# A hybrid encoder layer on eight cores: a deeper convolution pipeline with the memory's keys and values in it, and six later stages merged into one

## The chip, the cores and the metric

One Trainium2 chip, all eight of its cores. Each core runs the same program on one of eight batch entries, with no traffic between cores. The metric is the device time of the slowest core in microseconds (us). Each core has TensorE (PE in the profile; its weight loads are PEld), VectorE (DVE), ScalarE (ACT), GpSimd (POOL) and SyncE (SP, which here only issues DMAs).

## The reference

One encoder layer on 2048 tokens of width 1024 per core, with 256 memory tokens:

```python
h = _rms_norm(x, g_mix_pre[l])
proj = h @ w_in[l]
aq, ak, av, dqkv, dgate, dalpha, dbeta = jnp.split(proj, IN_SPLITS, axis=-1)
...
attn_o = _window_attention(aq, ak, av, attn_sink[l]).astype(x.dtype)
dn_o = _gated_deltanet(dqkv, dgate, dalpha, dbeta, conv_w[l], a_log[l], dt_bias[l],
                       g_dn_out[l]).astype(x.dtype)
mix = jnp.concatenate([attn_o, dn_o], axis=-1) @ w_out[l]
x = x + _rms_norm(mix, g_mix_post[l])
c = _memory_cross_attention(_rms_norm(x, g_cross_pre[l]), _rms_norm(mem, g_mem[l]),
                            w_cq[l], w_ckv[l], w_co[l])
x = x + _rms_norm(c, g_cross_post[l])
f = _swiglu(_rms_norm(x, g_ffn_pre[l]), w_gate_up[l], w_down[l])
x = x + _rms_norm(f, g_ffn_post[l])
```

`_gated_deltanet` runs a five-tap convolution with silu over 12 channel groups of 128 (four heads each of q, k and v), normalises q and k, and then a chunked delta rule in two directions. `_memory_cross_attention` has four heads of 256: softmax over the 256 memory tokens, with queries from the sequence and keys and values from the normed memory.

## The kernel before

The program is written out by hand for each engine (`tensor_program`, `scalar_program`, `vector_program`, `gpsimd_program`, `sync_program`), with a semaphore wait ahead of each dependent instruction. Every engine runs its list in order. All of SBUF is one tensor, `arena`, in which names are allocated and released; PSUM is eight banks of 512 f32 columns, `bank(i)`, or four pairs, `pbig`. The tokens are 16 tiles of 128 (index t) or four slices of 512 (index n4).

The work is cut into stages (`PHASES`, line 321). `begin(e, name)` lets an engine into a stage only when TensorE, ScalarE, VectorE and GpSimd have all finished the one before, so nothing overlaps across a boundary but DMAs issued earlier. In order:

- `norm_a`, `rope_t`, `proj`: RMS norm of x, rotary tables, input projection of queries, keys, values, gates.
- `attn`: window attention. ScalarE, then VectorE, prepare the sink logits (loaded at L1531) before TensorE's first score (L482).
- `conv`: `pe_conv` (L720) goes through the channel groups m = 0..11. Per group TensorE does four projections of 512 tokens (L731, 8 matmuls each), then the tail of group m-1 (`conv_tail`: norm matmuls L755 for q and k, transposes L767 for k and v), then the convolution (L741, five matmuls per 512 tokens with diagonal weights). ScalarE copies each projection into a padded buffer (L1069), takes Ln and Exp of the norm (L1051, L1053, one factor buffer per group parity), applies silu (L1082) and copies the transposes (L1058). VectorE multiplies by the factor (L1213). GpSimd builds the diagonal weights (L1415) and squares a whole group (L1428). Items take PSUM banks in the order of the list `CONV`, and an item waits until the one eight places earlier has been read.
- `dnp`: decay tables: some twenty small VectorE instructions (L1219 to L1253) with ScalarE's Exp and Ln between them, two rounds of small matmuls, then six writes to DRAM and nine reads back in another layout by SyncE (L1540 to L1546). GpSimd clears the buffers of the recurrence (L1433, L1436) and copies one table (L1434).
- `dn`: the recurrence, 32 units (16 chunks of 128 tokens, two directions). `beats` gives unit n its step r at beat 4n + r, the newest unit first. Step 0 makes the decay matrix (L827, L1099), step 1 its second exponential (L837, L1104) and GpSimd's products with it (L1499); steps 3 to 10 invert a matrix (L851, L855, L1108, L1345); steps 11 to 14 advance the state; units 16 to 31 add the gated output norm. At the end of its list GpSimd loads the output weights (L1443, L1444).
- `oproj`, `norm_b`, `norm_c`, `cproj`, `cross`, `co`, `norm_d`: output projection, with squared sum, root, scaling and residual add per tile (`act_ep`, `dve_ep`, `pool_ep`); norm of x1; norm of the two memory tiles; projections of memory keys (L570), values (L578) and queries (L587); cross-attention (L601, L610, L616); its output projection; norm for the feed-forward part. Each stage runs over all 16 tiles before the next begins.
- `ffn`: two halves of 1024 tokens; for 22 column tiles the gate and up matmuls (L654) with weights double-buffered by GpSimd's queue (L1482), then the down projection (L669 through `pe_pair`) with `wd`, loaded during `co` (L1471).

GpSimd's queue carries all weight loads, which convert f32 to bf16 on the way; SyncE's queue carries x, gains, constants and the output.

## Time and profile before

| | us |
|---|---|
| median of three runs | 1764.8 |
| profiled execution | 1765.93 |
| its span, slowest core (core 0) | 1764.4 |
| spans of the eight cores | 1751.9 to 1764.4 |
| busy on core 0: TensorE / ScalarE / VectorE / GpSimd | 1325.5 / 685.5 / 548.6 / 542.3 |
| mean granted TensorE clock, core 0 | 0.880 |

Times are from one profiled execution, counted from its first instruction on the core that took longest. The granted clock is a share of full speed: 1.00 is 2.4 GHz and 0.50 is 1.2 GHz. In a timeline row, "x32" merges 32 instructions, and the bracket gives the engine's idle time before it and what ended that. The names `arena` and `pb` stand for any SBUF and PSUM operand.

### The profile page before, as it was taken

The numbers are of one execution on the slowest core, as the hardware profiler recorded it, in microseconds if no ns is written. First come the engines' busy times: TensorE is split into PE (matmuls) and PEld (weight loads), VectorE is DVE, ScalarE is ACT, GpSimd is POOL, SyncE is SP. The second block draws the span as 40 slices with busy tenths as digits, with TensorE's granted clock in tenths as the row PEclk, the third lists the DMA queues.
The fourth block names the chain that finished last, engine by engine and source line by source line (L and its number), as shares of the span: only waits on it lengthen the run. The fifth ranks groups of instructions, "written<-read, shape, count | busy, mean of one in ns | idle before, by whom it ended". The sixth has DMA issues, their size and how long they took to land.

```text
span 1764.4 us, 24347 instructions; the slowest of 8 cores (1751.9 to 1764.4 us)
## 1 busy us (share of the span) xinstructions
PE 1325.5 (75%) x8195; PEld 674.7 (38%) x8195; DVE 548.6 (31%) x904; ACT 685.5 (39%) x1280; POOL 542.3 (31%) x433
## 2 busy tenths in 40 slices
PE   1248767678657659988739349887599999799997
PEld 1123331123223338876614224333344444344443
DVE  2453110001110148888714611343512111111111
ACT  3310035546655439988713611543511111111111
POOL 0013245543221238899816100035000012100012
PEclk9999785569787869999969579999599999899999
DMA  7300230000100000000044360353144411344301
GB/s 168 126 0 7 37 48 0 1 1 8 17 1 0 1 10 3 2 2 3 2 108 143 61 116 16 48 91 65 36 72 74 82 31 53 73 82 73 60 36 60
DMA packets 37812, 80.25 MB, mean 45 GB/s; under 512 B 5018, under 2 KB 20646, under 8 KB 37566
## 3 DMA queue, kind: packets, MB, share of 16 engines
q0 software_dynamic: 26928, 46.44, 16.7%
q1 hardware_dynamic: 10766, 32.27, 5.5%
q8 instruction: 71, 1.16, 0.3%
q14 instruction: 47, 0.39, 0.1%
HBM read 116.54 MB, written 8.59 MB: 71 GB/s over the span
## 4 chain that ended last, share of the span: by engine, by line
PE 59%; ACT 11%; DMA 9%; issue 7%; POOL 6%; DVE 6%; SPq 0%; ACTq 0%; POOLq 0%; DVEq 0%
PE pb L654 17%; PE pb L669 15%; PE pb L462 4%; PE pb L731 4%; PE pb L587 3%; PE pb L741 3%; DMA arena<-x 2%; ACT arena L360 2%; PE pb L475 2%; ACT arena L951 2%; PE pb L851 2%; DMA arena<-w_gu 2%; DVE arena L380 1%; DMA arena<-w_out 1%; POOL arena L1499 1%
## 5 line engine op out<-in xcount | busy, mean ns | idle before, releaser
L654 PE MATMUL pb<-arena 128*128 128x512 bf16 x1408 | 309.7, 383 | 23.9 <-DMA arena<-w_gu 23.7
L669 PE MATMUL pb<-arena 128*128 128x512 bf16 x1216 | 268.1, 384 | 28.2 <-DMA arena<-w_out 21.9
L654 PEld LDWEIGHTS pb<-arena 128*128 128x128 bf16 x1408 | 138.1, 99 | 195.2 <-issue 34.4
L669 PEld LDWEIGHTS pb<-arena 128*128 128x128 bf16 x1216 | 119.8, 99 | 176.2 <-issue 36.6
L424 POOL TENSOR_TENSOR arena<-arena 128x1024 f32<-128x1024 f32 x48 | 112.6, 2347 | 227.1 <-DVE arena L420 227.1
L1312 DVE TENSOR_TENSOR arena<-pb,arena 128x512 bf16<-128x512 f32 x88 | 56.8, 686 | 277.1 <-ACT arena L1038 276.9
L1038 ACT ACTIVATE arena<-pb 128x512 bf16<-128x512 f32 x88 | 47.8, 594 | 244.9 <-PE pb L654 244.8
L395 PE MATMUL pb<-arena 128*128 128x128 bf16 x400 | 50.6, 306 | 117.7 <-DVE arena L380 117.7
L410 ACT ACTIVATE arena<-pb 128x1024 f32<-128x1024 f32 x48 | 49.2, 1024 | 227.6 <-PE pb L669 227.6
L1108 ACT CAST arena<-pb 128x512 bf16<-128x512 f32 x224 | 124.4, 602 | 15.5 <-PE pb L855 12.0
L1482 POOL DMA_DIRECT2D arena<-w_gu x44 | 23.4, 532 | 313.3 <-PE pb L654 277.6
L462 PE MATMUL pb<-arena 128*128 128x512 bf16 x320 | 73.8, 395 | 49.8 <-ACTq L926 37.3
L851 PE MATMUL pb<-arena 128*128 128x128 bf16 x896 | 87.0, 220 | 21.2 <-DVE arena L1345 16.5
L731 PE MATMUL pb<-arena 128*128 128x512 bf16 x384 | 86.3, 384 | 6.4 <-POOL arena L1409 6.4
L395 PEld LDWEIGHTS pb<-arena 128*128 128x128 bf16 x400 | 38.7, 138 | 129.8 <-issue 129.8
L1345 DVE TENSOR_TENSOR arena<-pb,arena 128x256 bf16<-128x256 f32 x192 | 78.8, 420 | 23.2 <-PE pb L851 21.6
L1499 POOL TENSOR_TENSOR arena<-arena 128x512 bf16<-128x512 bf16 x64 | 78.7, 1251 | 19.2 <-ACT arena L1104 18.7
L1404 POOL TENSOR_TENSOR arena<-arena 128x512 bf16<-128x512 bf16 x60 | 67.1, 1150 | 55.9 <-ACT arena L951 55.9
L418 DVE RECIPROCAL arena<-arena 128x1 f32<-128x1 f32 x48 | 7.9, 164 | 230.2 <-ACT arena L412 230.2
L1382 POOL TENSOR_TENSOR arena<-arena 128x512 bf16<-128x512 f32 x20 | 25.3, 1265 | 169.4 <-DVE arena L1186 169.4
L855 PE MATMUL pb<-arena 128*128 128x128 bf16 x768 | 75.2, 221 | 0.0
L851 PEld LDWEIGHTS pb<-arena 128*128 128x128 bf16 x896 | 58.0, 97 | 37.2 <-issue 34.2
(197 smaller groups left out, 2125.2 us busy)
## 6 DMA issues: line engine op xcount, KB each, us to landing
arena<-w_gu POOLq DMA_DIRECT2D x44, 512.0 KB, 5.5
arena<-x SPq DMA_DIRECT2D x32, 512.0 KB, 3.6
out<-arena SPq DMA_DIRECT2D x16, 512.0 KB, 2.6
arena<-w_inr POOLq DMA_DIRECT2D x6, 1024.0 KB, 15.0
arena<-w_dn POOLq DMA_DIRECT2D x3, 1536.0 KB, 25.4
arena<-w_ckv POOLq DMA_DIRECT2D x4, 1024.0 KB, 11.8
arena<-w_cq POOLq DMA_DIRECT2D x2, 1024.0 KB, 10.2
arena<-w_co POOLq DMA_DIRECT2D x2, 1024.0 KB, 12.1
```

Of the source, the lines that this page charges most:

```text
L395: i = pe.transpose(out=bankb(t % 8)[:, c, :], in_=hb[t % 3][:, c * 128:(c + 1) * 128], identity=identb)
L424: pool.tensor_tensor(out=xout, in0=tmp, in1=xin, op=ALU.add).then_inc(ep_ad, 1)
L462: ins = pe.matmul(out=bank(b_), lhsT=w_[:, c, c_], rhs=hT[:, c, CS[n4]], start=c == 0, stop=c == 7)
L654: ins = pe.matmul(out=bank(B + 2 * a_ + nn), lhsT=w_[:, c, a_, :], rhs=h3T[:, c, CS[tg * 2 + nn]], start=c == 0, stop=c == 7)
L669: ins = pe.matmul(out=p2[:, CS[hf]], lhsT=lhs(c), rhs=w_[:, c, CS[hf]], start=c == 0, stop=c == nk - 1)
L731: ins = pe.matmul(out=bank(CBANK[x]), lhsT=w_[:, c, h * 128:(h + 1) * 128], rhs=hT[:, c, CS[n4]], start=c == 0, stop=c == 7)
L851: ins = pe.matmul(out=bz(n)[:, 128 * h:128 * h + 128], lhsT=Y[:, h, :], rhs=V[:, h, :], start=False, stop=True, skip_group_check=True)
L855: ins = pe.matmul(out=by(n)[:, 128 * h:128 * h + 128], lhsT=V[:, h, :], rhs=Y[:, h, :], start=False, stop=True, skip_group_check=True)
L1108: act.copy(out=Yb[n % 3][k % 2].rearrange("p h i -> p (h i)"), in_=by(n)).then_inc(l_c, 1)
L1345: dve.tensor_tensor(out=joined(Vb[:, 7 * d_ + k, :, :], d_, k), in0=joined(heads(bz(n)), d_, k), in1=bc(joined(lmask(d_, k), d_, k).unsque ...
L1404: pool.tensor_tensor(out=P, in0=P, in1=bc(mm_.unsqueeze(1), [128, 4, 128]), op=ALU.mult).then_inc(at_m, 1)
L1499: ins = pool.tensor_tensor(out=kqg[n % 4][:, :, a_, :], in0=kqT[:, :, t, a_, :], in1=heads(eg[n % 2]), op=ALU.mult)
```

## The change

The stages become `norm_a, rope_t, proj, mem, attn, conv, dnp, dn, mid, ffn`.

**Stage `mem`**, new between projection and attention, holds the computations of `dnp` and the norm of the memory tiles. Of `dnp` only GpSimd's clears stay in their place. SyncE loads the memory tiles, their gain and the decay parameters at the head of `proj`; the round trip through DRAM is issued at the head of `attn`, ahead of the sink logits.

```diff
-            begin(sp, "attn")
-            sp.dma_start(out=sk_f, in_=sink_d).then_inc(d_snk, 16)
...
+            begin(sp, "attn")
             sp.wait_ge(dp_a, 6)
             for w_ in range(6):
                 sp.dma_start(out=scr[w_], in_=gTs[:, w_, :]).then_inc(d_scr, 16)
...
+            sp.dma_start(out=sk_f, in_=sink_d).then_inc(d_snk, 16)
+            begin(sp, "conv")
...
             begin(pool, "dnp")
             pool.memset(Vb, 0.0).then_inc(s_z, 1)
-            pool.tensor_copy(out=Ltab[0:96], in_=bc(cbd[0:96, 20, 0:32].unsqueeze(2), [96, 32, 128])).then_inc(s_z, 1)
             for d_ in range(2):
                 pool.memset(Sb[d_][0], 0.0).then_inc(s_z, 1)
```

**Convolution.** The transposes of group m-2 instead of m-1 follow the norm of m-1; eight key items and four value items of the memory are put into the list; VectorE, not ScalarE, copies projections and transposes; the factor has a buffer per 512 tokens in turn; GpSimd squares 512 tokens at a time; the convolution waits for two copied projections, not four.

```diff
+        KV = {1: (0, 1), 2: (2, 3), 3: (4, 5), 4: (6, 7), 5: (8,), 6: (9,), 7: (10,), 8: (11,)}
         CONV = []
-        for m in range(13):
+        for m in range(14):
             if m < 12:
                 CONV += [("mm", m, n4) for n4 in range(4)]
-            if m >= 1 and (m - 1) // 4 < 2:
+            CONV += [("kv", m, i) for i in KV.get(m, ())]
+            if 1 <= m <= 8:
                 CONV += [("nm", m - 1, n4) for n4 in range(4)]
-            if m >= 1 and (m - 1) // 4 >= 1:
-                CONV += [("tr", m - 1, half) for half in range(2)]
+            if m >= 6:
+                CONV += [("tr", m - 2, half) for half in range(2)]
...
+                        if i < 8:
+                            ins = pe.matmul(out=bank(CBANK[x])[:, 0:256], lhsT=wsm[q4][:, c, TS[i % 4]], rhs=memT[:, c, :], start=c == 0, stop=c == 7)
+                        else:
+                            ins = pe.matmul(out=bank(CBANK[x]), lhsT=memT[:, c, TS[i % 2]], rhs=wsm[q4][:, c, :], start=c == 0, stop=c == 7)
...
+                        act.activation(out=rtmp[n4 % 2], in_=bank(CBANK[("nm", m - 1, n4)]), func=AF.Ln, bias=EPS).then_inc(cv_l, 1)
...
+                    for n4 in range(4):
+                        dve.wait_ge(cv_mm, 4 * m + n4 + 1)
+                        dve.tensor_copy(out=xbp[m % 2][:, 2 + n4 * 512:2 + (n4 + 1) * 512], in_=bank(CBANK[("mm", m, n4)])).then_inc(cv_x, 1)
...
+                    for n4 in range(4):
+                        pool.wait_ge(cv_s, 4 * m + n4 + 1)
+                        pool.tensor_tensor(out=sqb[m % 2][:, CS[n4]], in0=prb[m % 2][:, CS[n4]], in1=prb[m % 2][:, CS[n4]], op=ALU.mult).then_inc(cv_sq, 1)
```

**Recurrence.** The second exponential and GpSimd's products with it move from step 1 to step 5, `kqg` has three buffers, not four, and `kgb`, `gib` move from step 9 to 10. The output weights are loaded at step 6 of the last unit:

```diff
+            elif n == NU - 1 and r == 6:
+
+                pool.wait_ge(e_gm, NU)
+                pool.wait_ge(e_kq, NU)
+                for q in range(2):
+                    pool.dma_start(out=wo[q * 64:(q + 1) * 64, 0:4, :], in_=w_out[q * 256:(q + 1) * 256, :].rearrange("(j d) n -> d j n", d=64)).then_inc(d_wo, 16)
```

**Stage `mid`** takes the place of `oproj` to `norm_d`: a pipeline of 32 beats. `on(g, k)` is true while 0 <= g-k < 16: step k of tile or item g-k. An item is one head on 512 tokens. TensorE's order within a beat: output projection of cross-attention (13), transposes for the feed-forward part (15), first half of the queries (6), transposes of the probabilities (9), second half of the queries (6), values (9), transposes for the queries (2), scores (8), output projection of the mixer (0). Scores now have tokens in partitions and the softmax subtracts a row maximum. Waits and bodies are cut here:

```diff
+        def act_mid(act):
+            for g in range(MB):
+                if on(g, 9):
...
+                    act.mul(out=nb, in_=mx, mul=-1.0 / 16).then_inc(m_nb, 1)
...
+                    for i in range(4):
+                        ins = act.activation(out=Pb[u % 2][:, i, :], in_=pbig[2][:, 256 * i:256 * i + 256], func=AF.Exp, scale=1.0 / 16, bias=small[:, 40 + 4 * (u % 2) + i:41 + 4 * (u % 2) + i], accum_out=small[:, 48 + 4 * (u % 2) + i:49 + 4 * (u % 2) + i])
...
+                    act_rms(act, pbig[pair_o(t)][:], 2 * (t % 4), m_a1, t)
...
+                    act_rms(act, pbig[pair_c(t)][:], 16 + 2 * (t % 4), m_a2, t)
...
+                    act.copy(out=qcb[u % 4][:, 0, :], in_=bank(6)).then_inc(m_qa, 1)
...
+                    act.wait_ge(m_x1, t + 1)
+                    act_rms(act, x1[:, t, :], 8 + 2 * (t % 4), m_n1, t)
...
+                    act.copy(out=mixT[:, 2 * (u % 4):2 * (u % 4) + 2, CS[u // 4]], in_=pbig[2][:].rearrange("p (a n) -> p a n", a=2)).then_inc(m_oc, 1)
...
+                    act.wait_ge(m_x2, t + 1)
+                    act_rms(act, x1[:, t, :], 24 + 2 * (t % 4), m_n2, t)
```

`act_rms` is a Square with accumulation over 1024 columns, then Ln and Exp of the sum. VectorE's order in a beat: row maximum (9); reciprocals and four divisions of probabilities (9); scaling of the first projection (1); copy of turned tiles (15); scaling of the second (13); copy of turned probabilities (9); copy of the second query half (6); copy of turned tiles (2); scaling of x1 for the queries (1) and for the feed-forward part (13). GpSimd adds the two residuals (1, 13) and issues the weight loads: queries at beat 2, cross output at 5 and 7, down weights at 17 and 22, the first two gate/up tiles at 26. Scores and cross-attention's outputs share the banks of `pbig[2]`:

```diff
+                if on(g, 8):
+                    u = g - 8
...
+                    if u:
+                        pe.wait_ge(m_oc, u)
...
+                    for i in range(4):
+                        for dc in range(2):
+                            ins = pe.matmul(out=pbig[2][:, 256 * i:256 * i + 256], lhsT=qcb[u % 4][:, dc, TS[i]], rhs=kcT[:, 2 * (u % 4) + dc, :], start=dc == 0, stop=dc == 1)
```

**Feed-forward.** Its first two gate/up tiles are in SBUF when it begins; the last six of the 22 row blocks of the down weights are loaded at its start, ahead of the third tile:

```diff
             begin(pool, "ffn")
+            pool.dma_start(out=wd[2], in_=wdv[:, 16:22, :]).then_inc(d_wd, 16)
             for tg in range(2):
                 for i in range(NFF):
                     m = NFF * tg + i
-                    if m >= 2:
-                        pool.wait_ge(f_gu, m - 1)
+                    if m < 2:
+                        continue
+                    pool.wait_ge(f_gu, m - 1)
                     pool.dma_start(out=wg[i % 2].rearrange("p c a n -> p (c a n)"), in_=w_gu[i]).then_inc(d_w0 if i % 2 == 0 else d_w1, 16)
```

## Rows read from the trace of the kernel before

**Rows 1.** Stage table: stretch, busy us and instructions per engine, clock, DMA share, GB/s
```profile
244.90:376.90 132.00, 85.10 (x340) 16.48 (x340) 14.38 (x21) 66.66 (x126) 68.93 (x62) 0.56 0.11 17
376.90:606.50 229.60, 166.24 (x784) 76.67 (x784) 22.16 (x32) 129.27 (x193) 48.54 (x24) 0.85 0.03 5
606.50:636.90 30.40, 2.33 (x15) 1.52 (x15) 11.17 (x19) 3.74 (x7) 9.88 (x4) 0.50 0.07 15
890.00:913.00 23.00, 0.59 (x5) 0.39 (x6) 0.10 (x1) 0.59 (x1) 0.82 (x2) 0.50 0.90 205
913.00:1263.60 350.60, 260.94 (x1296) 127.38 (x1296) 138.74 (x201) 152.61 (x306) 85.35 (x44) 0.84 0.35 68
1263.60:1271.30 7.70, 0.00 (x0) 0.00 (x0) 0.00 (x0) 0.00 (x0) 1.14 (x2) 0.50 0.84 175
```

**Rows 2.** Two stretches of the recurrence, columns as in rows 1
```profile
704.00:720.00 16.00, 15.23 (x214) 12.59 (x212) 13.22 (x28) 15.19 (x31) 13.09 (x12) 1.00 0.01 4
800.00:816.00 16.00, 13.59 (x190) 11.18 (x187) 13.80 (x26) 13.77 (x30) 15.79 (x14) 1.00 0.01 3
```

**Rows 3.** Timeline of the convolution, one block and a half: start, us, instruction, idle before
```profile
427.00 7.07 PE L731 MATMUL pb<-arena 128*128 128x512 bf16 x32
...
436.32 1.02 PE L755 MATMUL pb<-arena 128*128 128x512 bf16 x4 [2.25 <-POOL arena L1428]
...
437.18 4.49 PE L741 MATMUL pb<-arena 128*128 128x512 bf16 x20
...
442.54 0.60 ACT L1051 ACTIVATE arena<-pb 128x512 f32<-128x512 f32 x1 [0.89 <-DVE arena L1213]
...
446.08 1.28 ACT L1082 ACT_TABLE_LOAD   x1
...
449.65 3.59 POOL L1428 TENSOR_TENSOR arena<-arena 128x2048 bf16<-128x2048 bf16 x1 [11.53 <-ACT arena L1082]
...
453.49 1.86 PE L755 MATMUL pb<-arena 128*128 128x512 bf16 x4 [4.92 <-POOL arena L1428]
```

**Rows 4.** By line: form, count, busy us, mean ns of one, idle before
```profile
L1281 DVE CAST arena<-pb 128x512 bf16<-128x512 f32 x16 | 11.1, 692 | 52.0 <-PE pb L587 52.0
L1499 POOL TENSOR_TENSOR arena<-arena 128x512 bf16<-128x512 bf16 x64 | 78.7, 1251 | 19.2 <-ACT arena L1104 18.7 <-issue 0.3
L360 ACT ACTIVATE arena<-arena 128x1024 bf16<-128x1024 f32 x50 | 52.6, 1052 | 43.1 <-DMA arena<-x 27.2 <-DMA arena<-mem 7.2 <-POOLq L1452 4.3
L380 DVE SCALAR_TENSOR_TENSOR arena<-arena 128x1024 bf16<-128x1024 f32 x50 | 64.2, 1284 | 5.5 <-DVE arena L376 0.4
L384 DVE COPY arena<-pb 128x1024 bf16<-128x1024 bf16 x25 | 17.1, 684 | 3.7 <-PE pb L395 3.7
L992 ACT CAST arena<-pb 128x256 bf16<-128x256 f32 x8 | 3.0, 373 | 7.6 <-PE pb L570 7.6
```

**Rows 5.** Timeline of the decay tables (`dnp`), 606.5 to 636.9
```profile
605.84 6.07 POOL L1433 MEMSET arena<- 128x7168 bf16 x1 [27.14 <-ACTq L1085]
...
609.35 2.65 DVE L1220 TENSOR_SCALAR arena<-arena 128x128 f32<-128x128 f32 x1
...
626.73 2.71 SPq L1540 DMA_DIRECT2D scr<-arena  x6
...
633.35 1.00 SPq L1546 DMA_DIRECT2D arena<-scr  x3
```

**Rows 6.** Timeline of the output projection: one tile's root, scaling and add
```profile
925.25 1.02 ACT L410 ACTIVATE arena<-pb 128x1024 f32<-128x1024 f32 x1 [2.04 <-PE pb L669]
...
926.46 0.20 ACT L412 ACTIVATE arena<-arena 128x1 f32<-128x1 f32 x1
...
927.03 1.28 DVE L420 SCALAR_TENSOR_TENSOR arena<-pb,arena 128x1024 f32<-128x1024 f32 x1
928.46 2.35 POOL L424 TENSOR_TENSOR arena<-arena 128x1024 f32<-128x1024 f32 x1 [0.95 <-DVE arena L420]
```

**Rows 7.** TensorE's clock after the two gaps of rows 3, in two stretches
```profile
453.40:461.50 8.10, 8.01 (x25) 3.13 (x26) 1.54 (x3) 4.96 (x7) 1.06 (x1) 0.66 0.00 0
436.30:448.60 12.30, 12.26 (x56) 5.42 (x56) 2.77 (x4) 8.70 (x13) 1.82 (x2) 1.00 0.55 87
```

964 lines of the change are left out of this document (493 added, 471 removed).

## The prediction, made before the changed kernel was run

> **What bounds the kernel now.** I read the stage table first, then the order of work in time inside the stages that the change touches, then the durations by line.
>
> The stage table [rows 1] is to be read for the share of TensorE's busy time and its granted clock. TensorE waits for something in every stage that the change rewrites: 166 us of 229.6 busy in the convolution at a mean clock of 0.85, 2 us of 30.4 in the decay-table stage behind it, under 1 us of 23.0 while the output weights arrive (DMA share 0.90), 261 us of 350.6 from the output projection to the third norm, none of 7.7 before the feed-forward part. The attention stage is at 0.56 of the clock and is not rewritten. The recurrence (636.9 to 890) is full: TensorE is busy 15.2 of 16 us in its first half, GpSimd 15.8 of 16 in its second [rows 2]. The feed-forward part, from 1271.3 to the end at 1764.4, is 493 us of dense matmuls that the change leaves alone.
>
> In the convolution a block is a chain [rows 3]. ScalarE takes Ln and Exp of a norm, waits 0.89 us for VectorE's multiply because one buffer holds the factor, four times over; then it loads a table (1.28), applies silu, and only then copies the next projection; GpSimd squares the whole block in 3.59 us; and TensorE's norm matmul has waited 4.92 us for that. From one norm matmul (436.32) to the next (453.49) a block takes 17.2 us, of which TensorE's own work is 12.5.
>
> **The change part by part.** The sum is made against the profiled execution, 1765.9 us with a span of 1764.4; the median of the runs is 1764.8, 1 us less.
>
> *Convolution.* TensorE's work at the full clock, per block: 32 matmuls in 7.07 us, 20 in 4.49, the norm's 4 in 1.0 [rows 3]. So 512 columns take 0.22 us and 128 a quarter of it. Twelve blocks give 12 x 11.56 = 138.7 and the eight norms 8.2. New here are the keys (64 matmuls of 256 columns, 7) and values of the memory (32 of 512, 7); the 128 transposes stay (7). Sum 168. With 4 us of memsets at the head (kept), 1.5 for a cold first block and 5 for the last transposes and copies I take 179. What hides the rest: ScalarE has two table loads (2.6), four Ln/Exp pairs that no longer wait (about 1.35 each, 5.4) and four silus (2.1), so 10 us per block against TensorE's 14. VectorE has four copies of 0.69 [rows 4], four multiplies of 0.69, transposes and keys, 7 to 8 us. GpSimd squares in quarters, at most 1.25 each [rows 4]; the first is ready some 2 us after the first silu, and the norm that reads it now stands behind the next block's 7 us of matmuls. If that cover fails the block falls back to the 17.2 us of today. Bounds 172 and 215; I take 179, near TensorE's sum, as no engine has over 75% of a block. **-50.6 us.**
>
> *Decay tables and memory norm.* Both now run between projection and attention. Of the old 30.4 us, the round trip through DRAM (from 626.73 to 636.9, ten of them [rows 1, 5]) goes under attention, the loads (2.5) go under the projection, and about 5 are an artefact: a VectorE instruction of 128 columns took 2.65 us beside GpSimd's memset of 6.07 [rows 5]. That leaves 13; the norm of two tiles adds two squares, two scalings, transposes and copies (1.05 + 1.28 + 1.0 + 0.68 each [rows 4], partly side by side), 7. I take 20; bounds 17 and 27. What does not move is GpSimd's memset of 6.07 and two small ones. They ran beside the tables' loads; now nothing runs beside them, and all engines wait 7.5 us ahead of the recurrence. 20 + 7.5 - 30.4: **-3 us.**
>
> *Attention.* SyncE's queue now issues the six writes and nine reads of the round trip ahead of the load of the sink logits. Issues and their wait take 626.73 to 634.35 today [rows 5], so the sinks land 7.6 us later. ScalarE, VectorE and TensorE wait for them at the head of the stage and nothing else is queued there: **+7.6 us** (bounds 5 and 11).
>
> *Recurrence.* The second exponential and its products are issued four beats later and three buffers replace four; no work is added. Its halves are bound by TensorE's and GpSimd's sums [rows 2], neither of which shrinks. **0**, bounds -8 and +8.
>
> *Output weights.* Their load moves from the end of GpSimd's list to the last unit's seventh beat, some 18 us earlier. Of the 23.0 us [rows 1] I leave 3, and count them in the merged part.
>
> *Merged part.* Six stages become 32 beats; in beat g each engine works on up to nine tiles at different steps, in a fixed order. I cost a beat by the longest circle of waits. Hand-overs included, a squared sum with its root is 1.4 us today and 1.7 with Ln and Exp, a scaling 1.4, GpSimd's add 2.5 [rows 6]; of x1, from memory, 1.85 [rows 4]. A maximum over 1024 columns is not in the trace; by the scaling, 1.25 (0.7 to 2.5). Four exponentials of 256 columns: 0.37 each [rows 4] and an accumulator read, so 2.0 (1.5 to 2.4). Dividing four bf16 tiles: 1.0 (0.4 to 1.7).
> - Start: weights 3, a cold projection 6.9, then 1.7 + 1.4 + 2.5 + 1.85 less what overlaps: 16.5.
> - Beats 2 to 5: the circle sum, scale, add, sum: 7.5 each, 30.
> - Beats 6 to 8: TensorE has 32 matmuls and transposes: 8 each, and 3 for the query weights (4.2 MB at 205 GB/s [rows 1], beside the x tiles): 27.
> - Beats 9 to 12: scores 0.95, maximum 1.25, negation 0.3, exponentials 2.0, then on the same engines sum 1.7, scale 1.4, add 2.5, sum 1.85, and only behind it the copy of the outputs (1.1) that frees the banks for the next scores: 13.2 each, 53.
> - Beats 13 to 16: exponentials done at 3.55; two sums and a copy, 7.55; x1 is there at 9.15, its sum at 11.0, the copy at 12.1, the second x1's sum at 13.95, VectorE's scaling at 15.4, and only then its next maximum: 15.5 each, 62.
> - Beats 17 to 21: 3.55 + 1.7 + 1.4 + 2.5, the copy at 9.6, then 1.85 + 1.4: 12.9 each, 64.5. Beats 22 to 24 without queries: 38. Beats 25 to 28: 7.5 each, 30. Tail 4.
>
> Together 325. It replaces 23.0 + 350.6 + 7.7 = 381.3 [rows 1]: **-56.3 us.** The stage had 350.6 for more work (memory norm, keys and values were in it), so the merging itself gains little: TensorE's sum there is some 212 us at the full clock, and ScalarE's chain sets most beats.
>
> A row speaks to a cost that I set at nothing. The 128-column VectorE instruction beside the memset took 2.65 us where 1024 columns take 0.68 [rows 4, 5], so it stood still while GpSimd worked. In the beats above, GpSimd's adds end before VectorE's divisions begin, so the sum holds nothing for it. The Trainium skill, "SBUF — State Buffer", section "Who interferes with whom", says that VectorE and GpSimd share a port pair as an exclusive lock, and that a VectorE instruction with two SBUF inputs, or in a two-port mode, blocks against GpSimd. By that rule the scaling of x1 and the divisions can each stand behind an add; the time is the second rival.
>
> *Feed-forward.* Its first two weight tiles are now loaded before; that wait (7.7) is already counted. But the last part of the down weights (3.1 MB, 15.3 us at 205 GB/s) goes into GpSimd's queue first, and the third tile (1 MB, 6 us at 175 GB/s [rows 1]) behind it: it lands at about 22 us, wanted at 15.6: **+6.5 us** (0 to 10).
>
> Sum: -50.6 - 3 + 7.6 - 56.3 + 6.5 = -95.8. 1765.9 - 95.8 = **1670 us**.
>
> **The rivals.**
> *The clock in the merged part (slower).* After a gap of 4.92 us TensorE's next 8 us ran at 0.66 of the clock, thus mostly at its lower level of 1.2 GHz, and after one of 2.25 at 1.00 [rows 3, 7]. The beats leave gaps of about 3 us, between the two. At 1.2 GHz throughout TensorE's work sets each beat: 7.7, 15, 19, 27, 19, 12 and 7.7 in the seven groups, 443 us with start and tail. That is +118: 1788 us, slower than before. It decides once the merged part is over 421 us. Against it: TensorE that has no pause at the lower level has always risen to the upper one in the stages here. The Trainium skill, "TensorE: Matmul & The Clock Gate", section "HAM oscillation — how this bites in real kernels", tells of such pauses as what keeps a kernel slow; the rows after 4.92 us agree.
> *VectorE stands still beside GpSimd's adds,* as it did beside the memset [rows 5]: one add's 2.35 us [rows 6] lost in each of sixteen beats is +38, 1708 us. For it: ScalarE's chain may run late enough to bring the two together. Against it: by my beats they are 2 us or more apart.
> *The convolution keeps its chain.* Twelve blocks at 17.2 and 9 at the ends are 215: +36, 1706 us. For it: two table loads per block stay. Against it: the buffer and the copies that made the chain are gone.
> *Longer beats.* An in-order wait that I don't see costs 3 us in 24 beats: +72, 1742 us, no measurable change.
> *Shorter beats.* The circles overlap better and TensorE's 13 us sets the full beats, 270 for the part: 1615 us.
>
> **How the numbers follow.** Forecast 0.50, clock 0.06, standing still 0.12, convolution 0.12, longer beats 0.10, shorter beats 0.10. A measurement tells about 2% from no change, so faster means under 1729.5 us. That holds for the forecast (0.48 of 0.50), nearly all of standing still and convolution (0.22), shorter beats (0.10) and a third of longer beats (0.04): 0.84. Slower by over 2%, above 1800, is the worse half of the clock case: 0.03. Within 2% is the rest, 0.13. The range runs from shorter beats' near end to longer beats' near end, 1620 to 1738; it leaves out the clock case, half of longer and half of shorter beats.
>
> **What would show it.** The convolution's stretch at 172 to 190 us with a granted clock near 1.00 and the norm matmul without a wait on GpSimd; 7 us of silence but for a memset ahead of the recurrence; TensorE waiting some 10 us after the start of attention behind the load of the sinks; the merged part at 300 to 350 us with beats of 13 to 15.5 us in its middle; one wait of about 6 us for gate/up weights early in the feed-forward part. Wrong would be a merged part over 380 us, or a convolution with gaps on TensorE in each block.

## The result, and the profile after

The changed kernel takes 1684.5 us (median of four runs, 1683.7 to 1687.9). The ratio of its time to the kernel before, run on the same chip, is 0.955 (95% interval 0.953 to 0.958): 4.5% faster. Executions in which the cores of one half of the chip ran longer at a lower granted clock than the others are left out of the ratios here and below, which leaves two of the kernel before on that chip, at 1762.7 and 1764.8 us. The profiled execution took 1687.9 us, 78.1 less than the profiled one of before, where 95.8 were forecast (1670 us).

The stage table of the changed kernel, on its slowest core (columns as in rows 1: stretch, busy us and instructions of TensorE, its weight loads, VectorE, ScalarE and GpSimd, clock, DMA share, GB/s). The seven rows are the decay tables with the memory norm, attention, convolution, the stretch ahead of the recurrence, the recurrence, the merged part, and the feed-forward part:

```profile
244.60:264.60 20.00, 4.17 (x31) 3.12 (x31) 12.23 (x24) 9.69 (x16) 3.67 (x1) 0.55 0.00 0
264.60:410.90 146.30, 84.65 (x340) 16.45 (x340) 14.39 (x21) 65.51 (x125) 68.92 (x62) 0.55 0.12 18
410.90:582.20 171.30, 166.05 (x880) 81.33 (x880) 70.44 (x108) 84.24 (x129) 55.08 (x51) 0.97 0.22 32
582.20:589.40 7.20, 0.00 (x0) 0.03 (x1) 0.00 (x0) 0.00 (x0) 7.00 (x3) 0.67 0.00 0
589.40:852.10 262.70, 221.58 (x2944) 180.93 (x2944) 201.94 (x384) 215.24 (x433) 220.65 (x195) 0.95 0.06 10
852.10:1190.40 338.30, 248.68 (x1344) 121.64 (x1344) 157.12 (x224) 154.11 (x432) 80.36 (x39) 0.88 0.27 60
1190.40:1686.30 495.90, 465.35 (x2112) 208.28 (x2112) 79.82 (x120) 73.98 (x140) 60.59 (x59) 0.97 0.34 66
```

Against the stages of before [rows 1], with the recurrence of before counted to its last copy (255.1 us, 2 us beyond the boundary that the prediction used, so 379.3 us remain for what the merged part replaces):

| part | before | after | measured | forecast |
|---|---|---|---|---|
| convolution | 229.6 | 171.3 | -58.3 | -50.6 |
| decay tables, memory norm, stretch ahead of the recurrence | 30.4 | 20.0 + 7.2 | -3.2 | -3 |
| attention | 132.0 | 146.3 | +14.3 | +7.6 |
| recurrence | 255.1 | 262.7 | +7.6 | 0 |
| merged part with its weights' wait | 379.3 | 338.3 | -41.0 | -56.3 |
| feed-forward part | 493.1 | 495.9 | +2.8 | +6.5 |

With 0.3 us of the projection these make the difference of the spans, 1764.4 - 1686.3. So the direction and the two large gains came, the convolution's above and the merged part's below the forecast, and attention and the recurrence took back 14 us more than forecast.

**Convolution.** A timeline of one block of the changed kernel (start, us, engine, instruction, count, idle before and its releaser), which answers to rows 3:

```profile
442.79 7.07 PE L749 MATMUL pb<-arena 128*128 128x512 bf16 x32
...
444.31 1.28 ACT L1097 ACT_TABLE_LOAD   x1
...
446.34 4.03 POOL L1508 TENSOR_TENSOR arena<-arena 128x512 bf16<-128x512 bf16 x4 [13.12 <-ACT arena L1097]
...
449.70 1.91 PE L758 MATMUL pb<-arena 128*128 128x256 bf16 x16
...
451.44 1.03 PE L767 MATMUL pb<-arena 128*128 128x512 bf16 x4
...
452.31 4.49 PE L789 MATMUL pb<-arena 128*128 128x512 bf16 x20
```

The norm (L767) has no wait in brackets; GpSimd's last quarter of the squares is done at 450.4, 1 us before it. Nor have the transposes of the key blocks:

```profile
507.65 1.06 PE L780 MATMUL pb<-arena 128*128 128x128 bf16 x16
```

TensorE was busy 166.05 us of the 166.10 from its first projection matmul to its last transpose (the same view, that stretch); in the kernel before it was 166.23 of 223.11, 96 matmuls fewer, at a granted clock of 0.86. The first block of the changed kernel still starts at the lower clock level: its 32 projection matmuls took 10.0 us where 7.07 is usual.

**Attention.** Its head in the timeline, SyncE's and GpSimd's issues and ScalarE's first instruction:

```profile
264.64 3.68 SPq L1624 DMA_DIRECT2D scr<-arena  x6
264.67 0.94 POOL L1467 DMA_DIRECT2D arena<-w_inr  x1 [15.93 <-ACTq L977]
...
276.37 2.85 SPq L1628 DMA_DIRECT2D arena<-scr  x6
...
280.35 0.26 SPq L1631 DMA_DIRECT2D arena<-sink  x1
282.98 0.21 ACT L980 ACTIVATE arena<-arena 1x8 f32<-1x8 f32 x1 [19.17 <-DMA arena<-sink]
```

The six small writes are issued by 268.3, but the reads that wait for them begin at 276.4: in the kernel before, 3.9 us lay between the first write's issue and the first read's (626.73 and 630.63); here it is 11.7, and two weight loads of 1 MB (w_inr) have been issued within that first microsecond.

**The merged part by groups of beats**, the eight groups of the prediction:

```profile
852.10:870.50 18.40, 9.70 (x33) 3.80 (x34) 2.57 (x2) 4.48 (x12) 2.34 (x1) 0.69 0.67 200
870.50:897.20 26.70, 20.95 (x96) 9.57 (x97) 11.38 (x11) 9.12 (x25) 8.85 (x5) 0.79 0.80 176
897.20:927.20 30.00, 24.80 (x130) 11.63 (x129) 12.88 (x14) 12.31 (x31) 10.16 (x6) 0.94 0.68 141
927.20:986.10 58.90, 44.57 (x241) 22.07 (x240) 28.41 (x45) 28.28 (x84) 9.39 (x4) 0.91 0.12 37
986.10:1042.20 56.10, 51.01 (x305) 26.35 (x304) 35.15 (x52) 36.54 (x100) 18.70 (x8) 1.00 0.00 1
1042.20:1109.30 67.10, 51.42 (x310) 26.15 (x309) 33.71 (x57) 32.69 (x96) 12.59 (x6) 0.97 0.18 32
1109.30:1149.20 39.90, 25.34 (x127) 12.06 (x126) 17.95 (x30) 17.67 (x54) 7.89 (x4) 0.77 0.30 54
1149.20:1190.40 41.20, 20.90 (x112) 10.02 (x112) 15.07 (x15) 13.02 (x36) 10.45 (x6) 0.75 0.15 26
```

The forecast was 16.5, 30, 27, 53, 62, 64.5, 38 and 34 (30 with the tail's 4). What sets a beat is seen in beat 10, in the timeline:

```profile
946.98 2.35 POOL L1528 TENSOR_TENSOR arena<-arena 128x1024 f32<-128x1024 f32 x1 [10.80 <-DVE arena L1317]
...
949.42 1.06 ACT L1024 ACTIVATE arena<-arena 128x1024 bf16<-128x1024 f32 x1 [3.10 <-POOL arena L1528]
...
951.09 1.01 ACT L1066 CAST arena<-pb 128x1024 bf16<-128x1024 f32 x1
...
952.25 1.03 PE L688 MATMUL pb<-arena 128*128 128x256 bf16 x8 [2.59 <-ACT arena L1066]
953.12 5.30 PE L699 MATMUL pb<-arena 128*128 128x512 bf16 x16
...
958.52 1.02 ACT L1024 ACTIVATE arena<-pb 128x1024 bf16<-128x1024 f32 x1 [1.46 <-PE pb L699]
```

ScalarE waits 3.10 us for GpSimd's add, sums x1, and only then copies the outputs (L1066), for which the scores (L688) have waited 2.59 us. That is the circle of the prediction. New is the end: after that gap TensorE runs the output projection (L699) in 5.30 us instead of 3.62, partly at the lower of its two clock levels (granted clock 0.68 over these matmuls), and ScalarE waits 1.46 us for it.

### The profile page after: what moved, and what is told of

It reads as the page before. It is cut to its first block, busy times and chain, and to the rows that moved or that the text cites. A ratio compares the mean times of both kernels' runs of the same rounds, so it can differ in the third digit from the quotient of the medians.

```text
span 1686.3 us, 25066 instructions; the slowest of 8 cores (1669.7 to 1686.3 us)
## 1 busy us (share of the span) xinstructions
PE 1318.1 (78%) x8355; PEld 677.6 (40%) x8355; DVE 618.4 (37%) x1008; ACT 647.6 (38%) x1351; POOL 544.9 (32%) x455
## 4 chain that ended last, share of the span: by engine, by line
PE 57%; ACT 11%; POOL 9%; issue 8%; DVE 7%; DMA 6%; SPq 1%; ACTq 0%; POOLq 0%; DVEq 0%
PE pb L597 18%; PE pb L612 9%; PE pb L749 5%; PE pb L487 4%; PE pb L789 3%; ACT arena L1024 3%; DMA arena<-x 2%; PE pb L699 2%; PE pb L500 2%; ACT arena L996 2%; PE pb L877 2%; POOL arena L1528 2%; POOL arena L1576 1%; DVE arena L1317 1%; DMA arena<-w_gu 1%
## 5 line engine op out<-in xcount | busy, mean ns | idle before, releaser
L597 PE MATMUL pb<-arena 128*128 128x512 bf16 x1408 | 309.7, 383 | 16.5 <-DMA arena<-w_gu 15.2
L597 PEld LDWEIGHTS pb<-arena 128*128 128x128 bf16 x1408 | 138.6, 99 | 187.3 <-issue 25.0
L612 PE MATMUL pb<-arena 128*128 128x512 bf16 x704 | 155.6, 385 | 4.8 <-DVE arena L1308 4.8
L1017 ACT ACTIVATE arena<-pb 128x512 bf16<-128x512 f32 x88 | 47.8, 594 | 244.9 <-PE pb L597 244.9
L1122 ACT CAST arena<-pb 128x512 bf16<-128x512 f32 x224 | 124.2, 603 | 15.1 <-PE pb L881 10.7
L487 PE MATMUL pb<-arena 128*128 128x512 bf16 x320 | 73.4, 394 | 49.3 <-ACTq L953 37.2
L612 PEld LDWEIGHTS pb<-arena 128*128 128x128 bf16 x704 | 69.6, 99 | 90.8 <-issue 10.4
L877 PE MATMUL pb<-arena 128*128 128x128 bf16 x896 | 86.8, 219 | 23.7 <-DVE arena L1414 19.0
L749 PE MATMUL pb<-arena 128*128 128x512 bf16 x384 | 87.7, 388 | 6.4 <-POOL arena L1482 6.4
L881 PE MATMUL pb<-arena 128*128 128x128 bf16 x768 | 74.7, 220 | 0.0
L1532 POOL TENSOR_TENSOR arena<-arena 128x1024 f32<-128x1024 f32 x16 | 37.6, 2347 | 113.5 <-DVE arena L1317 113.5
L877 PEld LDWEIGHTS pb<-arena 128*128 128x128 bf16 x896 | 57.9, 97 | 39.1 <-issue 36.1
L399 PE MATMUL pb<-arena 128*128 128x128 bf16 x144 | 18.2, 305 | 70.2 <-DVE arena L384 70.2
L996 ACT ACTIVATE arena<-pb 128x512 bf16<-128x512 f32 x92 | 48.5, 594 | 58.8 <-PE pb L534 58.6
## 6 DMA issues: line engine op xcount, KB each, us to landing
arena<-w_inr POOLq DMA_DIRECT2D x6, 1024.0 KB, 16.5
arena<-w_dn POOLq DMA_DIRECT2D x2, 2048.0 KB, 13.6
```

Source lines behind the costliest of these rows:

```text
L487: ins = pe.matmul(out=bank(b_), lhsT=w_[:, c, c_], rhs=hT[:, c, CS[n4]], start=c == 0, stop=c == 7)
L597: ins = pe.matmul(out=bank(B + 2 * a_ + nn), lhsT=w_[:, c, a_, :], rhs=h3T[:, c, CS[tg * 2 + nn]], start=c == 0, stop=c == 7)
L612: ins = pe.matmul(out=p2[:, CS[hf]], lhsT=lhs(c), rhs=w_(c)[:, CS[hf]], start=c == 0, stop=c == nk - 1)
L749: ins = pe.matmul(out=bank(CBANK[x]), lhsT=w_[:, c, h * 128:(h + 1) * 128], rhs=hT[:, c, CS[n4]], start=c == 0, stop=c == 7)
L877: ins = pe.matmul(out=bz(n)[:, 128 * h:128 * h + 128], lhsT=Y[:, h, :], rhs=V[:, h, :], start=False, stop=True, skip_group_check=True)
L881: ins = pe.matmul(out=by(n)[:, 128 * h:128 * h + 128], lhsT=V[:, h, :], rhs=Y[:, h, :], start=False, stop=True, skip_group_check=True)
```

## The experiments

All of them are edits of the changed kernel, and times are to be held against its 1684.5 us.

**The sink logits first.**

```diff
             begin(sp, "attn")
+            sp.dma_start(out=sk_f, in_=sink_d).then_inc(d_snk, 16)
             sp.wait_ge(dp_a, 6)
...
-            sp.dma_start(out=sk_f, in_=sink_d).then_inc(d_snk, 16)
             begin(sp, "conv")
```

> The load of the sink logits is issued ahead of the round trip through DRAM instead of behind it; nothing else differs from the changed kernel. Theory: the attention stage waits for that load alone, so its head falls from 22.4 us back to the 8.0 us of the kernel before, the stage from 146.3 to about 132, and the whole by 14 us to about 1670. Rival: the round trip's reads or the weight loads, which run at the same moment, hold the small load as well, and the head stays above 15 us: gain 7 us or less. Rival: something else at the head (a table load, a drain between stages) takes the wait's place and nothing is gained.

1669.1 us, ratio 0.945 (0.943 to 0.946). Its timeline:

```profile
263.85 0.23 SPq L1622 DMA_DIRECT2D arena<-sink  x1
264.59 4.61 SPq L1625 DMA_DIRECT2D scr<-arena  x6
...
277.03 3.09 SPq L1629 DMA_DIRECT2D arena<-scr  x6
```

The round trip is as slow as before the edit (12.4 us from first write to first read), but nothing waits for it. From the sinks' issue to the convolution's first matmul it is 133.9 us; the same distance was 150.1 in the changed kernel (from its first write's issue, 264.64, to 414.77). The theory's 14 us came, and 1 to 2 more (15.4 of the whole).

**The weight loads behind the sinks**, with the order on SyncE as in the changed kernel:

```diff
             begin(pool, "attn")
+            pool.wait_ge(d_snk, 16)
```

> The sink logits stay behind the round trip, as in the changed kernel, but GpSimd issues its two projection weight loads of 1 MB only when they have landed. Theory: in the changed kernel the six small writes took 9.4 us from the last issue because the weight loads stood in the same DMA engines (3.9 us from first issue to the next step before); with the loads out of the way the round trip takes 8 to 10 us again, the head of attention 15 to 16 us instead of 22.4, and the whole falls by about 7 us. Rival: the round trip is slow by itself at this place, for a reason that isn't the loads: no change. The loads are wanted only by the convolution, 140 us later, so their delay costs nothing in either case.

1676.0 and 1678.8 us, the lower one 7.7 under the lowest of the changed kernel (1683.7); two times give no interval. The first read is issued 4.1 us after the first write (265.73 and 269.83 in its timeline), and the stage to the convolution's first matmul takes 143.7. So of the 16.3 us that the edit before this one gained, 6.4 are contention with the weight loads, and the rest is the place in the queue. In the kernel before it was 135.9 us from the sinks' issue to the convolution's first matmul (244.97 to 380.83), so without the loads the round trip ahead of the sinks costs 7.8.

**The output weights' load at the end again**, as in the kernel before:

```diff
-            elif n == NU - 1 and r == 6:
...
             beats(pool, pool_unit)
+            pool.wait_ge(e_gm, NU)
+            pool.wait_ge(e_kq, NU)
+            for q in range(2):
...
```

> GpSimd issues the load of the output weights behind its last unit again, as in the kernel before, instead of in the last unit's seventh beat. The recurrence of the changed kernel is 262.7 us from its first matmul to its end against 254.9 before; 1.6 of the 7.8 us are there by the 13th unit, 6.2 arise in the last three. Theory: these 6.2 are GpSimd's 2.1 us of issuing in front of the last units' products, with VectorE 3.5 us and TensorE 4.2 us waiting behind it and TensorE's lower clock after that; the recurrence falls to 256 to 258 us, and the merged part starts with a wait of some 15 us for the weights: the whole is 8 to 14 us slower. Rival: the second exponential's later beat lengthens the tail, whoever issues what: 262 us again, and the whole 15 to 20 slower.

1702.7 us in one run. The tail of the recurrence is read from the last difference's exponential (L1113) to the last copy (L1153). In the changed kernel:

```profile
813.69 0.60 ACT L1113 ACTIVATE arena<-pb 128x512 f32<-128x512 f32 x1 [0.20 <-PE pb L852]
...
828.55 1.29 POOL L1583 DMA_DIRECT2D arena<-w_out  x2 [0.54 <-POOL arena L1576]
...
835.12 0.58 PE L877 MATMUL pb<-arena 128*128 128x128 bf16 x4 [4.16 <-DVE arena L1414]
...
851.26 0.59 ACT L1153 COPY arena<-pb 128x512 bf16<-128x512 bf16 x1 [1.97 <-PE pb L935]
```

and in the experiment:

```profile
816.97 0.60 ACT L1113 ACTIVATE arena<-pb 128x512 f32<-128x512 f32 x1 [0.20 <-PE pb L852]
...
852.07 0.59 ACT L1153 COPY arena<-pb 128x512 bf16<-128x512 bf16 x1 [2.00 <-PE pb L935]
```

37.6 us against 35.1; the kernel before took 31.4 (859.78 to 891.13). The theory is mostly wrong: the issuing costs 2.5 of the 6.2 us. The other 3.7 stay with the load out of the way. The experiment's trace shows where:

```profile
828.62 2.74 POOL L1581 TENSOR_TENSOR arena<-arena 128x512 bf16<-128x512 bf16 x2 [1.08 <-ACT arena L1118]
...
834.54 0.69 DVE L1430 TENSOR_REDUCE arena<-arena 128x4 f32<-128x512 f32 x1 [0.86 <-POOL arena L1593]
...
835.81 0.58 PE L877 MATMUL pb<-arena 128*128 128x128 bf16 x4 [1.50 <-DVE arena L1414]
```

GpSimd's products of the last unit (L1581), which the change moved four beats later, are now among the last units' work; VectorE waits 0.86 us for a square behind them (L1593), and TensorE 1.50 us for VectorE. That is some 1.1 us. From there on the same 72 matmuls stand in 16.3 us at a granted clock of 0.50, where the kernel before had 13.6 us at 0.80 (877.49 to 891.13): 2.6 us more. The later products were not undone by themselves, nor was the third buffer given back, so the trace alone speaks for this part. With the load at the end, TensorE then waits 21.8 us for the output weights, 1.2 in the changed kernel; that, less the 2.5, is the whole's 18 us.

**The copy of the outputs first**, on ScalarE:

```diff
-                if on(g, 1):
-                    t = g - 1
-                    act.wait_ge(m_x1, t + 1)
-                    act_rms(act, x1[:, t, :], 8 + 2 * (t % 4), m_n1, t)
                 if on(g, 9):
...
+                if on(g, 1):
+                    t = g - 1
+                    act.wait_ge(m_x1, t + 1)
+                    act_rms(act, x1[:, t, :], 8 + 2 * (t % 4), m_n1, t)
```

> In the merged part ScalarE copies the attention outputs ahead of the squared sum of x1, instead of behind it; the instructions are the same. Theory: in beats 9 to 24 ScalarE stands idle some 3 us for GpSimd's add while the outputs are ready, and TensorE then waits up to 2.9 us for the copy to free the score banks; copied first, the scores start 2 us earlier, but VectorE's maximum now waits behind its scaling of x1, so a beat gains 1.2 us, and up to 1.5 more where TensorE's gap no longer lowers its clock: the merged part falls from 337.8 to 308 to 320 us. Rival: the circle is held by VectorE or by GpSimd's add, not by the order on ScalarE: within 3 us of 338. Rival: x1's sum comes later by the copy's 1 us and the circle grows by that: 345 to 355.

1688.1 us, ratio 0.957 (0.954 to 0.959): no gain. The merged part is 336.3 us (854.0 to 1190.3). Beats 9 to 12 gained 4.7 us together, but beats 14 to 17 grew from 13.2 to 15.1 us each to 15.9 to 16.4 (from scores to scores). Its timeline in beat 14 shows what took the wait's place:

```profile
995.13 0.20 ACT L1036 ACTIVATE arena<-arena 128x4 f32<-128x4 f32 x1 [2.61 <-DVE arena L1330]
...
1001.26 1.89 PE L706 MATMUL pb<-arena 128*128 128x512 bf16 x8 [1.70 <-ACT arena L1056]
```

ScalarE waits for VectorE's maximum (L1330), which stands behind VectorE's scaling of x1, which waits for ScalarE's sum of x1.

**The maximum ahead of the scaling as well**, on VectorE, with the edit above:

```diff
-                if on(g, 9):
-                    u = g - 9
-                    dve.wait_ge(m_s, u + 1)
...
+                if on(g, 8):
+                    u = g - 8
+                    dve.wait_ge(m_s, u + 1)
...
                 if on(g, 1):
                     t = g - 1
                     dve.wait_ge(m_n1, 3 * t + 3)
```

> The copy of the outputs ahead of the sum of x1 as in the run before, and VectorE takes the maximum of the next scores ahead of its scaling of x1, instead of behind it. In the run before, ScalarE had 2.6 us without work in each beat because the maximum stood behind a scaling that waited for ScalarE's last root: the wait only changed its place, and beats 14 and 15 grew from 15 to 16.1 us by it. Theory: with both moved no engine waits for x1 inside the score chain; beats 9 to 12 take 11.5 us, 13 to 16 some 13.3 (TensorE's own work), 17 to 21 some 12, and the merged part falls from 337.8 to 305 to 318 us, the whole by 20 to 30. Rival: a third order on the same engines takes over at once and the part stays above 330. Rival: the clock: with TensorE's gaps inside the beat changed but not gone, matmuls at the lower level eat the gain; the part would stay at 325 or more with a granted clock below 0.90.

1661.7 us, ratio 0.940 (0.937 to 0.943). The merged part, and its four fullest beats within it:

```profile
857.20:1168.40 311.20, 242.60 (x1344) 120.00 (x1344) 157.41 (x224) 152.91 (x432) 80.44 (x39) 0.90 0.29 65
971.00:1027.00 56.00, 51.34 (x302) 26.66 (x303) 35.56 (x52) 35.67 (x104) 16.49 (x8) 1.00 0.03 11
```

The theory's time: 27 us less than the changed kernel's 338.3. The same 1344 matmuls now take 311 us; beats 10 to 12 take 11.1 to 11.4, and the fullest 14.6 to 15.0, over the 13.3 expected, since TensorE still has two gaps of 0.43 and 0.86 us in each. The maximum's move without the copy's was not run.

**The clear split over two engines.** VectorE clears `Vb[:, 0:7]`, GpSimd `Vb[:, 7:14]`.

> VectorE clears one half of the 7168-column buffer ahead of the recurrence and GpSimd the other, side by side, instead of GpSimd all of it in 6.07 us. Theory: the stretch without work on TensorE falls from 7.2 to about 4.2 us (half of the large clear plus the two small ones), the whole by 3. Rival: the two engines can't write at the same time, as VectorE stood still beside a GpSimd clear in the kernel before (128 columns in 2.65 us) and beside a GpSimd copy in the changed one (3.63 us): then the two halves run one after the other and the stretch is 6.5 us or more, less than 1 us gained, and VectorE's row shows a time far above what its columns cost elsewhere.

1683.1 us, ratio 0.953 (0.951 to 0.955). The timeline:

```profile
582.66 3.08 POOL L1515 MEMSET arena<- 128x3584 bf16 x1 [26.25 <-DVEq L1293]
583.62 3.04 DVE L1295 MEMSET arena<- 128x3584 bf16 x1 [1.32 <-DVEq L1296]
...
586.82 0.59 PE L851 MATMUL pb<-arena 128*128 128x512 bf16 x1 [5.55 <-POOL arena L1517]
```

TensorE's pause fell from 8.54 to 5.55 us, as the theory had it. Of the total only 1.4 us can be seen, the size of its scatter.

**ScalarE copies the convolution's projections again** (the four copies go from VectorE's program to the head of ScalarE's block).

> ScalarE copies the projections of the convolution again, ahead of its norms as in the kernel before; everything else as in the changed kernel, the memory keys and values too. Theory: with the four copies (0.6 us each) ScalarE has over 12 us of work in a block and they stand in the chain norm, logarithms, silu, squares, norm, so a block takes 15 to 16 us instead of 13.8, TensorE shows gaps in each block, and the convolution is 182 to 195 us instead of 171.3. Rival: the copies matter little, since the chain was broken by the filler between projection and norm and by the squares in quarters: 171 to 175 us. Rival: ScalarE's copies were the chain: blocks fall back to the 17.2 us of the kernel before, 205 us or more.

1686.9 us, ratio 0.954 (0.951 to 0.957). From first projection matmul to last transpose it is 164.8 us (410.07 to 574.89) against 166.1: nothing lost, as the first rival had it. (The copies of the transposes stayed on VectorE.)

**The memory's keys and values later:**

```diff
-        KV = {1: (0, 1), 2: (2, 3), 3: (4, 5), 4: (6, 7), 5: (8,), 6: (9,), 7: (10,), 8: (11,)}
+        KV = {5: (0, 1, 2, 3), 6: (4, 5, 6, 7), 8: (8, 9), 9: (10, 11)}
```

> The memory keys and values leave blocks 1 to 4 of the convolution and stand in blocks 5, 6, 8 and 9; the work is the same. Theory: the block's chain without them takes about 13.0 us (norm to logarithms 6.8, silu 3.4, squares 2.7), TensorE's own work 12.1, so blocks 2 to 4 run at 13.0 with TensorE waiting some 0.8 us for the squares, and the convolution is 173 to 176 us instead of 171.3: the items fill what the chain leaves open but don't break it. Rival: the items are what hides the squares: blocks without them fall back toward 17.2 us and the convolution is 182 us or more. Rival: TensorE is full either way: within 1 us of 171.

1686.3 us, ratio 0.955 (0.952 to 0.957); 165.4 us for the convolution by the same measure. Blocks 2 to 4 ran at 12.1 to 12.5: TensorE is full without the items, and the squares are in time. That is the second rival.

**One factor buffer** (`rtmp[m % 2]` in place of `rtmp[n4 % 2]`, with the wait for the multiply just before).

> One buffer for a block's norm factors again, so that ScalarE waits for VectorE's multiply after each pair of logarithm and exponential; everything else as in the changed kernel. Theory: the circle of a block (norm, four pairs, silu, squares, norm) is 12.9 us now against TensorE's 13.8, which hides it; three waits of 0.9 bring it to 15.6, more where the multiply stands behind VectorE's projection copy, and blocks 2 to 8 take 15.6 to 16.5 us, the convolution 184 to 191 instead of 171.3. Rival: as with the copies and the filler, one undone part alone stays hidden: 171 to 174.

1691.2 us, ratio 0.958 (0.956 to 0.961); the convolution 175.2 by the same measure, +9.1: between the theory and its rival.

**Copies, factor buffer and squares undone together.**

> Three parts of the convolution undone together: ScalarE copies the projections, one buffer holds the factors, GpSimd squares a block at once; the memory's keys and values stay between projection and norm, and transposes and their copies stay a block later on VectorE. Theory: with the factor's waits (2.7 us), the whole block's square (0.9 more behind the last silu than the last quarter) and the copies (2.3 of ScalarE) the circle is that of the kernel before, 17.2 us, less what the filler covers, which is nothing once the circle is longer than TensorE's work: 16.5 to 17.5 us in blocks 1 to 8, the convolution 193 to 203 us. Rival: the factor alone makes the circle: the same time as with that part alone undone. Rival: what made the old blocks long were the transposes copied by ScalarE, which stay with VectorE here: 171 to 176.

1705.6 us, ratio 0.966 (0.964 to 0.968); the convolution 189.7 us, +23.6, or 195 with the stage's 5 us of starts and ends: the theory. Its norms wait again:

```profile
490.49 1.86 PE L767 MATMUL pb<-arena 128*128 128x512 bf16 x4 [2.86 <-POOL arena L1506]
...
507.81 1.11 PE L767 MATMUL pb<-arena 128*128 128x512 bf16 x4 [1.84 <-POOL arena L1506]
```

**The transposes in the same block again**, all else as changed:

```diff
-            if m >= 6:
-                CONV += [("tr", m - 2, half) for half in range(2)]
+            if 5 <= m <= 12:
+                CONV += [("tr", m - 1, half) for half in range(2)]
```

> The transposes of a block stand right behind its norm again, in the next block's turn on TensorE, and not one block later; copies on VectorE, two factor buffers, squares in quarters and the memory's items as in the changed kernel. So far the three other parts undone together gave back 23.6 us of the convolution (166.1 to 189.7 from its first matmul to its last transpose), the copies alone nothing, the factor buffer alone 9.1. Theory: the largest part is this one: in the kernel before TensorE stood 10.2 us in each of the four key blocks for a transpose that needs the same block's norm, logarithms and multiply, and those blocks took 25 us, not the 17.2 that the forecast took for all; undone, the key blocks take 22 to 24 us instead of 14.7, and the convolution 195 to 205. Rival: with the factor free and VectorE's multiplies prompt, the wait is 6 to 7 us and part of it is taken back by the shorter wait for the next norm: 185 to 195. Rival: the old wait was ScalarE's copies in front of the logarithms, which are gone: within 5 us of 166.

1724.6 us, ratio 0.977 (0.974 to 0.979); the convolution 201.4 us (417.67 to 619.03), +35.3. In its timeline, and then in that of the kernel before (a stretch that rows 3 don't reach), the transposes of two key blocks:

```profile
502.01 1.86 PE L780 MATMUL pb<-arena 128*128 128x128 bf16 x16 [6.77 <-DVE arena L1286]
...
525.41 1.87 PE L780 MATMUL pb<-arena 128*128 128x128 bf16 x16 [6.77 <-DVE arena L1286]
```

```profile
507.27 1.86 PE L767 MATMUL pb<-arena 128*128 128x128 bf16 x16 [10.20 <-DVE arena L1213]
...
532.00 1.87 PE L767 MATMUL pb<-arena 128*128 128x128 bf16 x16 [10.20 <-DVE arena L1213]
```

Key blocks take 23.4 to 24.1 us instead of 14.7; before it was 24.7 to 26.0 from one of these transposes to the next. The time is the theory's, the wait of 6.8 us the first rival's. This one part is worth more than the three others together. The squares in quarters were not undone alone, nor all four parts at once.

**The gains together**: sinks first, copy and maximum first, the clear split with the first differences started beside it, and the wait for the cross-attention gain at its first use.

> Together: the sink logits first (gain measured at 15 to 17 us), copy and maximum ahead of x1's sum and scaling (24 to 26), the clear split over VectorE and GpSimd (1.5 to 3) with TensorE, ScalarE and the first differences started before it ends (another 1 to 3), and the wait for the second gain moved to its first use in the merged part (0 to 2). Theory: they lie in different stages and add: 1684.5 - 16 - 25 - 5 = 1638 us, 1634 to 1643. Rival: a gain in one stage is given back in the next, since loads that are in time today come late (the weights of the convolution, of the merged part, of gate and up): 1650 or more.

1635.5 us (1634.2 to 1637.4), ratio 0.927 (0.925 to 0.928): faster than both kernels, 49 us under the changed one, and the theory's time. The parts measured one by one make 15.4 + 22.8 + 1.4 = 39.6; most of the rest is in the two that were run only here. TensorE's pause ahead of the recurrence is 2.04 us, where the split clear alone left 5.55, and VectorE's first scaling of the merged part comes 7.3 us after the first projection starts, where it was 10.9. Nothing was given back.

## Why the prediction was right, and where not

The direction and the two large gains were right, and the time lies near the forecast, but 17.7 us of the 95.8 did not come, and more was missed than that. Three steps failed. The merged part's sum was 15 us short, since it left out the last two beats (the end took 7 us more) and held beats 9 to 12 at the full clock (6 more); 2 are the boundary of the old stages. The recurrence's "no work is added" cost 7.6. The attention term left out the weight loads that are issued with the round trip, 6.7. These 29.6 us were in part covered by luck: the convolution came out 7.7 better and the feed-forward part 3.7, by terms that were too large.

*Convolution: the size was nearly right, the reason was half of it.* TensorE's sum, 168 us, was right to 2 us (166.05 busy), and it sets the stage. The 179 put 10 us of starts and ends beside it; 5 came. But the account of the old time was wrong: the prediction took 17.2 us, read from the query blocks [rows 3], for all twelve. The key blocks took 25 to 26, with TensorE waiting 9.8 to 10.2 us for transposes of a block whose norm had just begun, and the value blocks 12. Moving the transposes a block later is worth 35 us of the stage; the parts that the prediction counted (factor buffer, squares, copies) are worth 24 together, of which the factor buffer alone gives 9 and the copies alone nothing; how the other 15 divide between the squares and their meeting with the two others stays open. For the same reason the rival's 215 us for a convolution that keeps its chain was too low: the kernel before took more with less work.

*Decay tables, memory norm, the stretch ahead of the recurrence: right.* 20.0 us for 20, 7.2 of a memset with nothing beside it for 7.5. *Output weights: right.* TensorE waits 1.2 us for them, and 21.8 with their load put back.

*Attention: right mechanism, half the size.* The sinks do wait behind the round trip. The term took the round trip's 7.6 us from the place where it ran alone [rows 5], and alone it costs 7.8 here too. The step that failed is the size, which put nothing down for what else is issued there: GpSimd issues two loads of 1 MB within a microsecond of it, and the writes wait beside them: +14.3, of which 6.4 by contention. The Trainium skill, "DMA: Bandwidth & Descriptors", section "Queues, rings and completion order", says that each DMA engine takes turns between the queues that have work for it, a whole packet at a time. The 11.7 us beside the loads against 4.1 without them fit this; which packets the writes stood behind, no run here shows.

*Recurrence: the step that failed is "no work is added".* It measured +7.6 for 0. 1.3 us is a table load on ScalarE that the old decay stage had done (590.50 in the trace, ahead of the first exponential). 6.2 arise in the last three units: 2.5 by GpSimd's issues of the output weights, which the prediction costed as a gain only and not as two microseconds of an engine that was full [rows 2]; 3.7 by a wait behind the later products and TensorE's lower clock after it, as far as the trace of the experiment with the load at the end shows.

*Merged part: right in kind, 15 us too small against the old stages.* 338.3 for 325, and the 2 us of boundary. Start: VectorE's first scaling (863.32) came 2.9 us after its root, since it waits at the head of its program for the second gain, which is loaded behind a tile of x. Beats 9 to 12: 14.7 for 13.2, for TensorE's matmuls at the lower clock and ScalarE's wait for them. The end: beats 29 and 30 were left out (the prediction went from 28 to a tail of 4 us). On TensorE the transposes of the last two tiles, at 1180.65 and 1188.21, are 7.6 us apart and as far behind the ones before them, so beats 25 to the end took 41.2 for 34. Beats 13 to 16 came out 6 better. That ScalarE's and VectorE's order, not their work, makes the circle, the runs show: two moves of unchanged instructions took 27 us from the part, and the first of them alone 2, with no gain in the whole.

*Feed-forward: a wait too large.* The down weights landed 13.0 us after their issue, not 15.3, and the third tile's load, issued 10 us into the stage, took 7.3 us, so it came at 17.5 and not at 22. TensorE waited 1.2, not 6.5.

*The rivals.* The clock did not hold the part at 1.2 GHz, but it took some of beats 9 to 12. VectorE did not stand still beside GpSimd's adds: the 64 scalings of 1024 columns have two means, 1283 and 1280 ns, in the view by line:

```profile
L1317 DVE SCALAR_TENSOR_TENSOR arena<-arena 128x1024 bf16<-128x1024 f32 x32 | 41.1, 1283 | 75.6 <-ACT arena L1028 75.6
L1317 DVE SCALAR_TENSOR_TENSOR arena<-pb,arena 128x1024 f32<-128x1024 f32 x32 | 41.0, 1280 | 31.1 <-ACT arena L1028 17.9 <-DMA arena<-g_cross_pre 13.1
```

One from PSUM at 991.65 took its 1.28 us though an add ran from 989.81 to 992.16; those with both inputs in SBUF came behind the adds in the full beats. In the decay tables a VectorE instruction of 256 columns with two inputs in memory took 3.63 us beside GpSimd's copy of 3.67 (245.39 and 245.07), against 0.43 alone. The Trainium skill, "SBUF — State Buffer", section "Who interferes with whom", has it so: a VectorE instruction with two inputs in SBUF contends with a GpSimd instruction that reads it, one with a single such input, outside the two-port modes, does not. The rows agree.

## What to carry to other kernels

Read a pipeline's period in every kind of block that it has, not in one: the kind with the longest wait may be the one that the change removes. A small transfer that moves takes the neighbours of its new place; price it with what else is issued in that microsecond, and put what is wanted first first in the queue. In a chain over in-order engines look for work that stands ahead of the circle and is not in it; here moving one such instruction only showed the next, and the gain came with the second.

## What was not expected of the hardware

Six writes of 32 KB to DRAM took 4 us by themselves and 12 beside two weight loads of 1 MB, from the first issue to the reads that wait for them. And after two pauses of TensorE of the same length, 2.87 us, it resumed at different levels: the eight score matmuls took 1.86 us at 967.09 (granted clock 0.50, that is 1.2 GHz) and 1.03 us at 981.81 (1.00, that is 2.4 GHz). The length of a single pause does not tell the clock after it. Whether the two halves of the clear ran at the same time stays open: VectorE's 3584 columns took 3.04 us both times that they were run beside GpSimd's, and were never run alone. GpSimd's half, 3.08 us against 6.07 for the whole, was not slowed; VectorE's ended 0.9 us after it.
